# Attention scores from two matmul passes, with the high and low parts of the keys in the two halves of the partitions

## What was changed

The keys of group g get a tensor of their own: their high part stands in the partitions of the group, as before, and their low part in the other 64 partitions. The high part of the queries of a group stands in both halves. So one pass over 128 partitions adds high x high and high x low, and a second pass over 64 partitions adds the queries' low part times the keys' high part. The evacuations of the keys (kw, ks) and of the queries are made for each group separately, on 64 partitions, by ScalarE and VectorE; the queries' high part is then copied to the other half by ScalarE. The compressed keys are copied for both groups at once. The q stage stands 8 fill steps behind the ks stage and 11 ahead of the first scores, where it was 11 and 8. The query transposes wait for the first bank of the selected keys only.

```diff
+    fill(8)
+    out.append(("pre", "q"))
     fill(11)
-    out.append(("pre", "q"))
-    fill(8)
...
-    KT_H = sb("kT_high", [P, (NT + NW) * P], F32R, KT_AT)
-    KT_L = sb("kT_low", [P, (NT + NW) * P], F32R, KT_AT + 6656)
-    QT_H = sb("qT_high", [P, HPG, P], F32R, QT_AT)
-    QT_L = sb("qT_low", [P, HPG, P], F32R, QT_AT + 2048)
+    KT = [sb(f"kT_{g}", [P, (NT + NW) * P], F32R, KT_AT + 6656 * g) for g in range(NG)]
+    QT_H = [sb(f"qT_high_{g}", [P, HPG, P], F32R, QT_AT + 2048 * g) for g in range(NG)]
+    QT_L = sb("qT_low", [P, HPG, P], F32R, QT_AT + 2048 * NG)
...
+    def group_rows(g):
+        return slice(g * DK, (g + 1) * DK)
...
 # ScalarE, pre stages kw, ks, q
-                            act.activation(to[:, c0 + c:c0 + c + w], ps[:, bank, 0:w], ACT.Copy, scale=gain_col(i)).then_inc(pre_act, 1)
+                            for g in range(NG):
+                                own = group_rows(g)
+                                ins = act.activation(to[g][own, c0 + c:c0 + c + w], ps[own, bank, 0:w], ACT.Copy, scale=gain_col(i, own))
+                            ins.then_inc(pre_act, 1)
+                            if i == "q":
+                                act.wait_ge(pre_act, pre_count("q", 1))
+                                for g in range(NG):
+                                    copy(to[g][group_rows(1 - g), :], to[g][group_rows(g), :].bitcast(F32)).then_inc(q_twice, 1)
...
 # VectorE, pre stages kw, ks, q
+                            for g in range(NG):
+                                own, cols = group_rows(g), slice(c0 + c, c0 + c + w)
+                                if i == "q":
+                                    low, high = (x[own, :, :].rearrange("p i t -> p (i t)") for x in (QT_L, QT_H[g]))
+                                else:
+                                    low, high = KT[g][group_rows(1 - g), cols], KT[g][own, cols]
+                                ins = dve.scalar_tensor_tensor(low, ps[own, bank, 0:w], gain_col(i, own), high.bitcast(F32), ALU.mult,
+                                                               ALU.subtract)
+                            ins.then_inc(pre_dve, 1)
...
 # TensorE, scores
+                if r % (2 * HPG) == 0:
+                    pe.wait_ge(q_twice, g + 1)
+
+                def both_passes(o, keys, cols):
+                    nc.tensor.matmul(o, QT_H[g][:, i, :], keys[:, cols], start=True, stop=False, skip_group_check=True)
+                    return nc.tensor.matmul(o, QT_L[rows, i, :], keys[rows, cols], start=False, stop=True, skip_group_check=True)
+
...
-                    keys = [x[rows, c0 + b * BW:c0 + b * BW + w] for x in (KT_H, KT_L)]
-                    ins = three_passes(ps[:, 2 + b, 0:w], q, keys, True, True)
+                    ins = both_passes(ps[:, 2 + b, 0:w], KT[g], slice(c0 + b * BW, c0 + b * BW + w))
...
 # TensorE, query transposes
-                        pe.wait_ge(pre_act, pre_count(i, 0))
-                        pe.wait_ge(pre_dve, pre_count(i, 0))
+                        through = pre_count(i, 0) - (1 if i == "q" else 0)
+                        pe.wait_ge(pre_act, through)
+                        pe.wait_ge(pre_dve, through)
...
-    nc = bacc.Bacc("TRN2", target_bir_lowering=False, num_devices=NCORES)
+    nc = bacc.Bacc("TRN2", target_bir_lowering=False, num_devices=NCORES, dynamic_dma_scratch_size=2048)
```

More of the change, by code:

```diff
@@ L316, in take @@
         return a
-    F_AT, KT_AT, QT_AT = take(16384), take(13312), take(4096)
+    F_AT, KT_AT, QT_AT = take(16384), take(13312), take(6144)
     R_AT, T_AT, KK_AT = take(4096), take(4096), take(10752)
@@ L376, in program @@
     masks = sb("masks", [P, S + NW * P + NCP], BF16, take(2 * (S + NW * P + NCP)))
-    kcT_H = sb("cmp_kT_high", [P, NCP], F32R, take(4 * NCP))
-    kcT_L = sb("cmp_kT_low", [P, NCP], F32R, take(4 * NCP))
+    kcT = sb("cmp_kT", [P, NG, NCP], F32R, take(4 * NG * NCP))
     vcx = sb("cmp_v", [NCP, NG, DK + 1], F32, take(8 * (DK + 1)))
@@ L415, in program @@
     pre_full, pre_act, pre_dve = sem("rows_transposed"), sem("rowsT_by_act"), sem("rowsT_by_dve")
+    q_twice = sem("query_rowsT_in_both_halves")
     pe_out, lb_step, lb_exp = sem("pe_columns_out"), sem("lb_step"), sem("lb_exp")
@@ L846, in _ @@
                     else:
-                        to, c0 = pre_to(i, 0)
+                        c0 = NT * P if i == "kw" else 0
                         for n, (bank, w, c) in enumerate(pre_banks(i)):
                             act.wait_ge(pre_full, pre_count_full(i, n + 1))
-                            act.activation(to[:, c0 + c:c0 + c + w], ps[:, bank, 0:w], ACT.Copy, scale=gain_col(i)).then_inc(pre_act, 1)
+                            to = [QT_H[g][:, :, :].rearrange("p i t -> p (i t)") if i == "q" else KT[g] for g in range(NG)]
+                            for g in range(NG):
[6 more added lines that the diff above has]
+                                    copy(to[g][group_rows(1 - g), :], to[g][group_rows(g), :].bitcast(F32)).then_inc(q_twice, 1)
                 elif stage == "hidden":
@@ L861, in _ @@
                     act.wait_ge(cmp_full, 2)
-                    for g in range(NG):
-                        copy(kcT_H[g * DK:(g + 1) * DK, :], ps[g * DK:(g + 1) * DK, 7, g * NCP:(g + 1) * NCP]).then_inc(cmp_act, 1)
+                    copy(kcT[:, :, :].rearrange("p g n -> p (g n)"), ps[:, 7, 0:NG * NCP]).then_inc(cmp_act, 1)
                 elif stage == "gate_tanh":
@@ L1118, in _ @@
                     else:
-                        (to, c0), (hi, _) = pre_to(i, 1), pre_to(i, 0)
+                        c0 = NT * P if i == "kw" else 0
                         for n, (bank, w, c) in enumerate(pre_banks(i)):
                             dve.wait_ge(pre_act, pre_count(i, 0) + n + 1)
-                            dve.scalar_tensor_tensor(to[:, c0 + c:c0 + c + w], ps[:, bank, 0:w], gain_col(i),
-                                                     hi[:, c0 + c:c0 + c + w].bitcast(F32), ALU.mult, ALU.subtract).then_inc(pre_dve, 1)
+                            for g in range(NG):
[7 more added lines that the diff above has]
+                            ins.then_inc(pre_dve, 1)
                 elif stage == "hidden":
@@ L1132, in _ @@
                 elif stage == "compressed":
+                    dve.wait_ge(cmp_act, 2)
                     for g in range(NG):
-                        dve.wait_ge(cmp_act, 2 + g)
-                        dve.tensor_tensor(kcT_L[g * DK:(g + 1) * DK, :], ps[g * DK:(g + 1) * DK, 7, g * NCP:(g + 1) * NCP],
-                                          kcT_H[g * DK:(g + 1) * DK, :].bitcast(F32), ALU.subtract).then_inc(cmp_dve, 1)
+                        low = group_rows(1 - g)
+                        dve.tensor_tensor(kcT[low, g, :], ps[low, 7, g * NCP:(g + 1) * NCP], kcT[low, g, :].bitcast(F32),
+                                          ALU.subtract).then_inc(cmp_dve, 1)
                 elif stage == "gate_f":
@@ L1412, in scores @@
                 g, i = divmod(h, HPG)
-                rows = slice(g * DK, (g + 1) * DK)
-                q = [x[rows, i, :] for x in (QT_H, QT_L)]
+                rows = group_rows(g)
+                if r % (2 * HPG) == 0:
[3 more added lines that the diff above has]
+                    return nc.tensor.matmul(o, QT_L[rows, i, :], keys[rows, cols], start=False, stop=True, skip_group_check=True)
                 if r:
@@ L1423, in scores @@
                 for b, w in enumerate(spans):
-                    keys = [x[rows, c0 + b * BW:c0 + b * BW + w] for x in (KT_H, KT_L)]
-                    ins = three_passes(ps[:, 2 + b, 0:w], q, keys, True, True)
+                    ins = both_passes(ps[:, 2 + b, 0:w], KT[g], slice(c0 + b * BW, c0 + b * BW + w))
                 if r % 2:
-                    keys = [x[rows, :] for x in (kcT_H, kcT_L)]
-                    ins = three_passes(ps[:, 3, WIN - BW:WIN - BW + NCP], q, keys, True, True)
+                    ins = both_passes(ps[:, 3, WIN - BW:WIN - BW + NCP], kcT[:, g, :], slice(0, NCP))
                 ins.then_inc(sc_full, 1)
@@ L1448, in values @@
                 if r == 0:
-                    pe.wait_ge(cmp_act, 3)
+                    pe.wait_ge(cmp_act, 2)
                     pe.wait_ge(b_out, 2 * NW)
```

## The computation

```python
kc, ks, kw = prep_k(kc), prep_k(ks), prep_k(kw)      # rms norm and rope
q = rope(rms_norm(q, q_gain), cos, sin)
kc = compress(kc, pe_k, w1_k, w2_k)                  # 63 compressed keys
...
s = jnp.einsum('bghqd,bgnd->bghqn', qb, kc).astype(jnp.float32) * scale     # compressed
...
s = jnp.einsum('bghqd,bgqkd->bghqk', qb, k_sel).astype(jnp.float32) * scale # selected
...
s = jnp.einsum('bghqd,bgkd->bghqk', qb, kwb).astype(jnp.float32) * scale    # window
```

## Baseline

| what | value |
|---|---|
| runs | 405.82 us median of two |
| profiled execution | 405.71 us, span of the slowest core 403.8 us |
| busy TensorE, VectorE, ScalarE | 93%, 65%, 48% of the span |
| chain that ended last | TensorE 76%, VectorE 11%, DMA 5% |
| 120 to 178 us (rounds) | TensorE busy 57.84 of 58 us, VectorE 32.82 |
| 178 to 190 us | TensorE busy 10.12 of 12 us |
| 190 to 283 us (rounds) | TensorE busy 92.93 of 93 us, VectorE 41.03 |
| 94 to 97 us | TensorE busy 0.08 of 3 us |
| granted clock, 97 to 100 and 100 to 103 us | 0.68 and 0.75 (1.00 before and after) |
| first score matmul starts | 118.27 us, after 0.36 us idle |

### Profiler output for the unedited kernel

The page is one execution under the profiler, slowest core; times in us unless marked ns, Lnnn a source line. Parts: engine busy times, 40 slices in busy tenths (PEclk is TensorE's granted clock), DMA queues, the critical chain, the costliest instruction groups (busy, mean ns, idle before and its releaser), DMA issues.

```text
span 403.8 us, 5329 instructions; the slowest of 8 cores (398.3 to 403.8 us)
## 1 busy us (share of the span) xinstructions
PE 375.6 (93%) x1999; PEld 313.2 (78%) x1999; DVE 261.8 (65%) x480; ACT 195.0 (48%) x284; POOL 6.4 (2%) x16
## 2 busy tenths in 40 slices
PE   2888999997999999998999999999778999999996
PEld 2877888885878787876888988888666788888885
DVE  2896349568563746567545422326697998999973
ACT  5983412572143322254222012325774999999660
POOL 0000000000000000014000000000000000000000
PEclk9999999998999999999999999999989999999999
DMA  7997200291370101014311232322748799999971
GB/s 186 314 332 191 82 0 0 66 251 48 95 219 2 52 0 54 2 52 145 110 54 59 97 105 104 105 104 80 233 114 250 208 329 340 334 340 292 340 267 52
DMA packets 17448, 60.66 MB, mean 150 GB/s; under 512 B 2064, under 2 KB 2320, under 8 KB 17424
## 3 DMA queue, kind: packets, MB, share of 16 engines
q1 hardware_dynamic: 17136, 60.07, 47.6%
q10 hardware_dynamic: 288, 0.26, 0.3%
HBM read 59.80 MB, written 0.52 MB: 149 GB/s over the span
## 4 chain that ended last, share of the span: by engine, by line
PE 76%; DVE 11%; DMA 5%; ACT 3%; issue 3%; SPq 1%; ACTq 0%; DVEq 0%
PE ps L1311 37%; PE ps L1402 21%; PE ps L1455 6%; PE ps L1439 3%; DMA x_raw<-xT 3%; DVE v_low L508 2%; DVE w_low L508 2%; DMA w_raw<-w_main 2%; DVE squares_sum L959 2%; PE ps L1495 2%; PE ps L1534 2%; PE ps L1554 2%; ACT w_high L731 1%; PE ps L1625 1%; PE ps L1544 1%
## 5 line engine op out<-in xcount | busy, mean ns | idle before, releaser
L508 DVE TENSOR_TENSOR v_low<-v_raw,v_high 128x1024 fp32r<-128x1024 f32 x68 | 79.7, 1220 | 5.3 <-ACT v_high L731 4.7
L731 ACT ACTIVATE v_high<-v_raw 128x1024 fp32r<-128x1024 f32 x68 | 68.1, 1053 | 7.5 <-DMA v_raw<-w_main 7.5
L876 ACT ACTIVATE probs<-ps,negmax 128x1024 f32<-128x1024 f32 (+2 forms) x24 | 16.9, 740 | 94.8 <-DVE negmax L1079 94.8
L1311 PE MATMUL ps<-w_high,hT_high 128*128 128x512 f32 (+2 forms) x104 | 38.8, 373 | 12.3 <-DVE hT_low L952 10.8
L508 DVE TENSOR_TENSOR w_low<-w_raw,w_high 128x1024 fp32r<-128x1024 f32 (+1 forms) x32 | 37.0, 1172 | 18.0 <-ACT w_high L731 17.5
L731 ACT ACTIVATE w_high<-w_raw 128x1024 fp32r<-128x1024 f32 (+1 forms) x32 | 31.7, 1007 | 14.5 <-DMA w_raw<-w_main 7.5
L1402 PE MATMUL ps<-w_high,hT_high 128*128 128x512 f32 x88 | 36.5, 415 | 1.7 <-DVE w_low L508 1.7
L1311 PE MATMUL ps<-w_low,hT_high 128*128 128x512 f32 (+2 forms) x104 | 37.8, 363 | 0.0
L1311 PE MATMUL ps<-w_high,hT_low 128*128 128x512 f32 (+2 forms) x104 | 37.7, 363 | 0.0
L1402 PE MATMUL ps<-w_low,hT_high 128*128 128x512 f32 x88 | 36.5, 415 | 0.0
L1402 PE MATMUL ps<-w_high,hT_low 128*128 128x512 f32 x88 | 35.7, 406 | 0.0
(11 more groups left out here) (214 smaller groups left out, 710.1 us busy)
## 6 DMA issues: line engine op xcount, KB each, us to landing
v_raw<-w_main SPq DMA_DIRECT2D x68, 512.0 KB, 9.6
w_raw<-w_main SPq DMA_DIRECT2D x28, 512.0 KB, 5.5
x_raw<-xT SPq DMA_DIRECT2D x7, 512.0 KB, 12.3
w_raw<-w_cmp SPq DMA_DIRECT2D x4, 512.0 KB, 5.6
w_raw<-w_b SPq DMA_DIRECT2D x4, 280.0 KB, 9.7
x<-x_own SPq DMA_DIRECT2D x1, 512.0 KB, 7.6
out<-x SPq DMA_DIRECT2D x2, 256.0 KB, 2.0
tree_masks<-c_tree SPq DMA_DIRECT2D x1, 448.0 KB, 4.6
```

What stands on the lines that cost most here:

```text
L508: eng.tensor_tensor(low[:, 0:w], raw[:, 0:w], high[:, 0:w].bitcast(F32), ALU.subtract).then_inc(lo, 1)
L731: copy = lambda o, i: act.activation(o, i, ACT.Copy)
L876: ins = act.activation(probs[:, c:c + w], SCORES[:, c:c + w], ACT.Exp, bias=negmax[:, 2 * i + n:2 * i + n + 1], scale=-1.0)
L1311: ins = nc.tensor.matmul(o, a[i], b[j], start=first and n == 0, stop=last and n == 2, skip_group_check=True)
```

## A guess before measuring

TensorE was taken to set the pace in the sixteen attention rounds. The terms -7.0 + 1.4 + 1.2 = -4.4 us took 405.8 to 401.4 us, with a range of 397.5 to 406.0.

## Measured

New time over old: 1.0266, so slower.

The changed kernel takes 417.01 us (median) against 406.8 us for the kernel before; the ratio is 1.0266, with a 95% interval of 1.022 to 1.0313. It is slower by some 10 to 11 us, where 4.4 us less were forecast. The profiled execution took 416.32 us. The ratio compares mean times without two executions of the changed kernel (439.93 and 453.26 us), in which the cores of one die were granted a lower clock.

A forecast was written before the change was run, and what follows sets the result against it.

The forecast's parts named there:

- TensorE sets the pace in the rounds: Sixteen attention rounds, about 118 to 282 us: TensorE busy nearly throughout, chain of waits on it, projection matmuls filling in.
- The saving of 7.0 us in the rounds: Score matmuls go from six to four (even rounds, 0.46 us each) and nine to six (odd, 0.42 us): 7.0 us.
- The cost of the preparation: Before the scores, work on half the partitions is doubled: 1.4 us for window keys plus 1.2 us before first scores.
- the longer wait for the prepared keys: Window-key work on ScalarE and VectorE doubles ahead of key preparation TensorE already awaits 2.92 us: 1.4 us delay.
- the longer way from the transposes of the selected keys to the first scores: Selected-key split and query work double, partly hidden by earlier transposes and three more fills: first scores 1.2 us later.
- The way named for ending slower: Longer TensorE idle before key transposes stretches the low clock; with longer preparations, 408 us; no chance of its own given.

## Review

### Why the prediction was wrong

The main cause of the slowdown is the alternation of score passes over 128 and over 64 partitions. With the same four and six passes, but both over 128 partitions, the kernel took 405.44 us instead of 417.01: 11.6 us hang on the alternation, and without it the change would have made no difference that can be measured (ratio 0.9983, interval 0.9949 to 1.0017).

- **That TensorE sets the pace in the rounds held.** The time from the first score matmul to the last followed the passes one for one: 152.3 us with three passes over 64 partitions, 145.7 with two over 128, 156.5 with two alternating ones.
- **The saving of 7.0 us in the rounds is the step that failed.** It came from counting a third of the matmuls away at the old step of 0.23 us between 512-column matmuls, and took for granted that a pass over 128 partitions and one over 64 follow each other as two equal passes do. They don't: the step is 0.43 us, and in the trace the weights of the next pass load only as its own matmul starts, where in a run of equal passes the load begins 0.23 us ahead of it (whether this late load is the cause of the wait or goes with it, no run tells). The kernel before had this price in its trace, once where an even round's scores meet the fill: steps of 0.32 and 0.34 us in place of two of 0.23. The prediction put it at nothing. The rounds grew by 4.2 us on cores at an undisturbed clock instead of shrinking by 7.0. The passes of one kind put behind one another, with nothing else changed, brought the kernel from 417.01 to 407.46 us. In the kernel before, widening only the middle of its three passes to 128 partitions, with as many matmuls and the old preparation, made it 428.35 us. The count itself was right: with both passes over 128 partitions the rounds were 152.3 - 145.7 = 6.6 us shorter, near the 7.0.
- **What the Trainium skill says of it:** its page "TensorEngine Tiling (Array Packing)", section "Key Properties", states that a change of the tiling mode, as opposed to a change of tile, drains TensorE, and its section "Available Configurations" lists arrays of 128 rows and of 64 rows as different modes. This case's traces agree that a change costs time: about 0.2 us for each beside 512-column matmuls (0.43 - 0.23). The drain itself is in no row.
- **The cost of the preparation had the right mechanism and the wrong size.** Half the partitions cost as much as all of them (0.75 us on VectorE for 512 columns of 64 or of 128), so the evacuations of keys and queries doubled; 2.6 us were forecast. With the new preparation and score passes that take as long as before, the kernel took 411.35 us against 405.73: 5.6 us (on the mean of its cores 3.6 us ahead of the first scores and 0.7 us, unexplained, behind the last). With the 4.2 us of the rounds this makes 9.8 of the 10.2 us lost (417.01 - 406.8). On the mean of the cores the first scores came 4.3 us later in the changed kernel (120.33 against 116.06 us). Of this, 1.6 us are the longer wait for the prepared keys (1.4 forecast), 1.3 us the longer way from the transposes of the selected keys to the first scores (1.2 forecast), and 0.2 us an earlier lag. The remaining 1.2 us were not in the sum: the stretch from the transposes of the compressed keys to those of the selected keys grew from 13.25 to 14.41 us, as seven of the eight cores, where it had been three, spent part of it at the lower of the two clock levels (1.2 GHz) behind the longer wait, three of them twice as long. The slowest core sets the time, so it pays more than the mean: there the granted clock was 0.50 from 100 to 103 us and 0.61 in the next 3 us.
- **The way named for ending slower** was this low clock together with the longer preparation, at 408 us. Both are there, but they only take back the gain, as the 405.44 us with both passes over 128 partitions shows. What made the kernel slower was not named at all.

### What to carry to other kernels

Before counting matmuls away, look at the shapes that stand next to each other: a pass over 64 partitions between passes over 128 costs about 0.2 us at each border here, almost as much as a whole 512-column matmul (0.23 us). Fill the narrow pass up to the partitions of its neighbours, with something that may be added: here it was the other group's low queries times the keys' low parts, a product of two small remainders. Passes of one kind behind one another saved 7.7 us of the rounds here, against 10.8 us with the narrow passes filled up, but the order that was tried also changed the scores that came out. And splitting an evacuation by partitions doubles its time, so price it where the engine behind it already waits, with the low clock that a longer idle of TensorE leaves behind.

### What the runs showed that was not expected

The granted clock also fell to its lower level where TensorE was never idle by the records. In the slowest core of the changed kernel it was 1.00 from 150 to 153 us and 0.52 from 153 to 156, with TensorE busy 3.00 of 3.00 us in both; what came just before was an odd round's alternating score passes, from 151.26 to 153.06 us. In the kernel before, with its three passes over 64 partitions, the mean granted clock between 124 and 265 us was 1.00 on all cores; with its middle pass widened it was 0.94 to 0.99, and the rounds spread from 167.1 to 173.0 us. Over all cores, three low stretches began in the rounds of the changed kernel and 24 in those of the kernel with the widened middle pass, and every one began within 0.7 us of a batch of alternating score passes or during it. None began in the rounds of the kernel before, with both passes over 128 partitions, with three over 64, or with the passes grouped by kind. Why the alternation lowers the clock was not tried; a low stretch like that one cost about 1.5 us (158.1 against 156.5 us in the rounds).
